# Padding the constants to 48 rows, loading c in 16 parts, and moving two small loads behind the first stage

## The diff under test

The array of constants is padded with zero rows from 34 to 48, and its transfer writes 48 partitions. `c` (1024 numbers, still to one partition) is described as 16 parts of 64. The load of `gbw` moves from behind the second `p1` piece to behind the first piece of the stage after (`ka` 0), and the load of `xo` from behind the last `p1` piece to behind the last `asc` piece, which is the last piece of the first stage.

```diff
+CONST_ROWS = 48
...
-            sp.dma_start(c_row, crow[None, :]).then_inc(c_in, 16)
+            sp.dma_start(c_row.rearrange("p (a b) -> p a b", a=16), crow.rearrange("(a b) -> a b", a=16)[None])\
+                .then_inc(c_in, 16)
             for n in range(after_q):
                 load(n)
-                if n == PLACE["p1", 1]:
+                if n == PLACE["asc", KT - 1]:
+                    sp.dma_start(xo, xo_in).then_inc(own_in, 16)
+                if n == PLACE["ka", 0]:
                     sp.dma_start(gbw, gbw_in).then_inc(gbw_sem, 16)
-                if n == PLACE["p1", KT - 1]:
-                    sp.dma_start(xo, xo_in).then_inc(own_in, 16)
...
-            act.dma_start(pt[0:N_B + 2, 0:TROW + 16], consts).then_inc(small_in, 16)
+            act.dma_start(pt[0:CONST_ROWS, 0:TROW + 16], consts).then_inc(small_in, 16)
...
-            "in_consts": np.concatenate([shape_constants(core), np.concatenate([a["rel_bias"], mixers])], axis=1),
+            "in_consts": np.concatenate([np.concatenate([shape_constants(core),
+                                                         np.concatenate([a["rel_bias"], mixers])], axis=1),
+                                         np.zeros((CONST_ROWS - N_B - 2, TROW + 16), np.float32)]),
```

## The program it belongs to

```python
def hybrid_layer(x, c, w_in, w_out, cmp_pe, cmp_w1, cmp_w2, w_ada, b_ada, ln_g, ln_b, rel_bias):
    shift, scl, gate = jnp.split(c @ w_ada + b_ada, 3, axis=-1)
    h = x * (1 + scl[:, None]) + shift[:, None]                  # x is 512 x 1024, c is 1024
    qa, ka, va, za, qb, kvb, gb, zb = jnp.split(h @ w_in, IN_OFFSETS, axis=-1)
    o_a = dilated_attention(heads(qa, H_A) * qscale, heads(ka, H_A), heads(va, H_A), rel_bias[:, :H_A].T)
    ...
    kc = compress(k_c, cmp_pe[0], cmp_w1[0], cmp_w2[0])
    vc = compress(v_c, cmp_pe[1], cmp_w1[1], cmp_w2[1])
    o_b = nsa_attention(q_b, kc, vc, k_s, v_s, k_w, v_w, jax.nn.sigmoid(gb), tbl_b)
    y = jnp.concatenate([o_a * jax.nn.silu(za), o_b * jax.nn.silu(zb)], axis=-1) @ w_out
    return layer_norm(ALPHA * x + (1 + gate[:, None]) * y, ln_g, ln_b)
```

## Where the time went without the edit

| what | before |
|---|---|
| median of 3 runs | 172.32 us (171.54 to 172.73) |
| profiled execution, slowest core (core 5) | span 169.8 us |
| spans of the 8 cores | 165.4 to 169.8 us |
| busy TensorE / VectorE / ScalarE | 153.6 / 101.5 / 65.9 us |
| moved by DMA | 41.77 MB, mean 246 GB/s |
| chain that ended last: TensorE / DMA / VectorE | 59% / 14% / 11% |

### Its profile

How to read it: one execution, slowest core, us unless ns; L and a number is a source line. 1 busy time by engine, 2 the same in 40 slices (tenths; PEclk the granted TensorE clock), 3 DMA queues, 4 the chain that set the end, 5 groups by cost and what they waited for, 6 DMA issues and landing times.

```text
span 169.8 us, 2380 instructions; the slowest of 8 cores (165.4 to 169.8 us)
## 1 busy us (share of the span) xinstructions
PE 153.6 (90%) x880; PEld 114.3 (67%) x880; DVE 101.5 (60%) x165; ACT 65.9 (39%) x102; POOL 49.5 (29%) x49
## 2 busy tenths in 40 slices
PE   6996989999999799999999992999996999999950
PEld 4555868888888578734788872889884645566730
DVE  0067567776682669650539489519999931483084
ACT  3205255335541572121890916130856411135200
POOL 6603031133202200704059599950560000000000
PEclk9999999999999999999999997599999999999995
DMA  5999999996999999991099999991999986810001
GB/s 49 283 255 280 319 322 383 317 312 269 374 264 331 307 343 339 312 274 29 0 294 314 316 299 317 307 374 31 335 377 287 346 284 215 263 52 4 0 0 62
DMA packets 13220, 41.77 MB, mean 246 GB/s; under 512 B 1636, under 2 KB 2148, under 8 KB 13208
## 3 DMA queue, kind: packets, MB, share of 16 engines
q1 hardware_dynamic: 12452, 40.39, 73.3%
q10 hardware_dynamic: 756, 1.22, 2.9%
HBM read 41.31 MB, written 0.30 MB: 245 GB/s over the span
## 4 chain that ended last, share of the span: by engine, by line
PE 59%; DMA 14%; DVE 11%; issue 7%; SPq 4%; ACT 3%; DVEq 0%; ACTq 0%
PE ps L926 12%; PE ps L972 9%; DMA tb<-in_stream 8%; PE ps L889 7%; PE ps L891 6%; PE ps L890 6%; DMA raw<-in_stream 5%; PE ps L922 5%; DVE c_bc L804 4%; PE ps L1204 3%; SPq L385 3%; PE ps L1045 3%; PE ps L1101 2%; ACT w_hi L507 2%; PE ps L1062 2%
## 5 line engine op out<-in xcount | busy, mean ns | idle before, releaser
L651 DVE TENSOR_TENSOR raw_lo<-raw,w_hi 128x1024 fp32r<-128x1024 f32 x10 | 15.8, 1582 | 16.5 <-ACT w_hi L507 16.4
L456 POOL TENSOR_TENSOR raw_lo<-raw,w_hi 128x1024 fp32r<-128x1024 f32 x8 | 20.3, 2559 | 17.2 <-ACT w_hi L507 17.2
L462 POOL TENSOR_TENSOR h_lo<-h_full,h_hi 128x512 fp32r<-128x512 f32 x8 | 10.4, 1294 | 42.2 <-ACT h_full L567 42.2
L521 ACT ACTIVATE lg<-lg,small 128x512 f32<-128x512 f32 x12 | 8.7, 722 | 29.4 <-DVE small L753 29.4
L507 ACT ACTIVATE w_hi<-raw 128x1024 fp32r<-128x1024 f32 x18 | 18.6, 1052 | 2.6 <-DMA raw<-in_stream 2.5
L972 PE MATMUL ps<-raw,ho 128*64 128x512 f32 x64 | 15.4, 603 | 0.0
L926 PE MATMUL ps<-h_hi,w_hi 128*128 128x512 f32 x48 | 13.6, 423 | 0.0
L804 DVE SCALAR_TENSOR_TENSOR c_bc<-raw,cols,c_bc 128x1024 f32<-128x1024 f32 x7 | 13.2, 1887 | 0.2
L889 PE MATMUL ps<-w_hi,h_hi 128*128 128x512 f32 x32 | 13.3, 416 | 0.0
L926 PE MATMUL ps<-h_lo,w_hi 128*128 128x512 f32 x48 | 13.2, 393 | 0.0
L891 PE MATMUL ps<-w_hi,h_lo 128*128 128x512 f32 x32 | 13.0, 406 | 0.0
(11 more groups left out here) (194 smaller groups left out, 318.2 us busy)
## 6 DMA issues: line engine op xcount, KB each, us to landing
raw<-in_stream SPq DMA_DIRECT2D x62, 512.0 KB, 8.3
before_kt<-in_stream SPq DMA_DIRECT2D x5, 512.0 KB, 10.6
tb<-in_stream SPq DMA_DIRECT2D x3, 512.0 KB, 15.4
raw<-in_stream SPq DMA_DIRECT2D x6, 256.0 KB, 12.6
tb<-bias_rows ACTq DMA_DIRECT2D x4, 272.0 KB, 8.8
before_kt<-in_stream SPq DMA_DIRECT2D x1, 256.0 KB, 10.7
tb<-in_stream SPq DMA_DIRECT2D x1, 256.0 KB, 13.3
lg<-in_xo SPq DMA_DIRECT2D x1, 256.0 KB, 6.6
```

Of the source, the lines that this page charges most:

```text
L456: nc.gpsimd.tensor_tensor(part(1, n), src, part(0, n).bitcast(F32), ALU.subtract).then_inc(lo_pool, 1)
L462: nc.gpsimd.tensor_tensor(hlv[:, k, :], h_full[:, SEQ * (k % 2):SEQ * (k % 2) + SEQ], hhv[:, k, :].bitcast(F32), ALU.subtract).then_inc(hl ...
L651: nc.vector.tensor_tensor(part(1, n), src, part(0, n).bitcast(F32), ALU.subtract).then_inc(lo_dve, 1)
```

## Expected

The first stage's transfers were taken to bound the kernel: some 2.5 us gained at the first transfer, perhaps 1.5 more at the second, 3.2 us of 4 counted as the slowest core decides, giving 169.1 us, range 166.6 to 172.0.

## Measured

Run time went down by 0.8%.

The changed kernel took 171.09 us (median of 20 runs) beside 172.27 us for the kernel before on the same chip: ratio 0.992, 95% interval 0.9893 to 0.9947. It is faster by 0.8%, less than half of the 1.9% that was forecast. The mean span of its eight cores is 166.6 us; that of the kernel before, in the runs beside the experiments, 167.8 us.

A forecast was written before the change was run, and what follows sets the result against it.

The forecast's parts named there:

- uneven constants hold the stage's first transfers back: First stage, transfers: an uneven split of the constants would put some engine 3 to 4 us behind the others.
- the division: First stage: 3.5 MB at about 300 GB/s should need about 12 us from 4 us, not last until 20.6 us.
- that transfer's 14.43 us: First stage, chain of waits: a stream transfer of 14.43 us, after which TensorE works almost without a gap.
- evening it out gives 2 us, and the second block 2.5 us: First stage: evened constants give an estimated 2 us at both transfers; with 96 KB and an issue less, 2.5 at the first.
- 256 KB and an issue less in front of the last piece give about 1.5 us more at the stage's end: Near the first stage's end: 256 KB (0.9 us) and 0.43 us of issue less before the second transfer; perhaps 1.5 us more.
- the overlap: Between the first stage's two transfers: TensorE sets the time, so gains partly follow each other, 2.5 us, perhaps 1.5 more.
- the 8.57 us transfer in the chain of waits: Near the first stage's end: the chain's second stream transfer, 8.57 us, counted as a place where the change gains.
- the gain lasts behind the stage: Behind the first stage: TensorE carries the chain, so most lasts; own columns about 1 us later, product needed about 15 us on.
- core 0's early constants stand for its early end: Core 0 against core 5: constants came 2.3 us sooner and it ended 4.2 us sooner, taken as support.
- a second clock drop in a stretch that TensorE sets: Earlier stages: a second drop like that near 119 to 127 us (some 3.4 us) would leave about 174 us; slower 0.05.

## Afterwards

### Why the time fell, and why by less than forecast

**The main cause.** The forecast was 169.1 us, 3.2 us less than before; the kernel took 171.09, 1.2 us less than the 172.27 beside it. That lies inside the forecast's range, which reached up to 172.0, but the outcome is the one, within 1%, that had a chance of only 0.15. The change shortens the first stage by 1.3 us (its end went from 62.3 to 61.0 us, mean of eight cores), and the rest of the kernel is as long as before, 105 us. Of the 1.3 us, 0.8 come up to the second of the stage's eight blocks, which starts on TensorE at 20.2 us and not at 21.0, and 0.5 behind it. Neither place had the time to give that was forecast: two of the 16 DMA engines stood 1.8 us behind the other fourteen, not 3 to 4, and behind the second block TensorE was busy already for 40.2 of 41.2 us (mean of eight cores), so that a sooner last transfer could save about 1.0 us at most. The gain is made of small parts. With both loads moved and the constants left at 34 rows the kernel had a ratio of 0.9933 to the kernel before, with the constants padded and nothing else changed 0.9966 (interval up to 1.0008), with everything 0.992. The stream itself became hardly faster: two neighbouring cores together moved 637 to 641 GB/s from 8 to 44 us before and 640 to 647 after.

**That uneven constants hold the stage's first transfers back: right in kind, too large in size.** The 34 rows did go to 2 engines and the 48 go to 16. That such a lag reaches the stage's end is shown by giving 34 packets more to each of two engines of the changed kernel: they fell 4.1 us behind, the second block started 3.6 us later and the stage ended 3.7 us later. But the lag there was to remove was 1.8 us, the prediction took 3 to 4. It came from dividing 3.5 MB by 300 GB/s, 11.7 us from the first bytes at 4 us, where the transfer that lets the second block start (its rows of `w_ada` for the scale) landed at 20.6 us on core 5, the slowest. On that core the fourteen other engines had landed at 18.7 us, and 4.1 MB had moved from 4 us on, at 279 GB/s. So the step that failed is the division, and with it that all of the rest was laid to the lag: of the 4.9 us between the 11.7 and the 16.6 that it took, 2.0 are bytes left out of the sum (4.1 MB instead of 3.5, at 300 GB/s), 1.0 is the rate, and 1.9 are the lag. Most of that transfer's 14.43 us was bytes, not a lagging engine.

**That evening it out gives 2 us, and the second block 2.5 us: it gave 0.8.** At the transfer that lets the second block start, the slowest engine came down to 0.4 us behind the third-slowest, 1.4 us of catching up, but the fourteen others took over the constants and finished 0.2 us later, although the gates' weights were out of their way. With their issue gone from in front of it, counted at 0.64 us, the transfer was issued 0.3 us sooner (5.6 against 6.0 us, means of eight cores). It landed 1.3 us sooner. Not all of that reached TensorE: on cores 1, 3, 4 and 7 VectorE was still at the first block and turned to the piece only 0.8 to 1.1 us after it had landed, while before the change it did so within 0.4 us on every core. Nor did the constants' own landing help further: on these four cores they now come by 6.2 to 6.6 us, but VectorE still starts its first reduction at 7.5 us, as it waits for `c` on all partitions, which the change did not bring any sooner. The second block went from 21.0 to 20.2 us.

**That 256 KB and an issue less in front of the last piece give about 1.5 us more at the stage's end: they gave about 0.6.** With the own columns' load alone moved the ratio is 0.9954 and the mean span 0.6 us shorter; the stage's last piece, the last `asc`, took 7.4 us from its issue to its landing instead of 8.1. With the whole change the last piece was issued 1.5 us sooner than before (44.3 against 45.7 us, means of eight cores), took 8.3 us and landed 1.3 us sooner. From the second block to the stage's end it took 40.8 us instead of 41.3. The step that failed is the overlap: the 8.57 us transfer in the chain of waits ran beside TensorE's work on earlier blocks, and TensorE's idle time between the second block and the stage's end was 1.0 us before and 0.7 after. The bytes and the issue were added in full where TensorE had only that 1.0 us of waits to lose.

**That the gain lasts behind the stage: right.** The rest of the span was 105.2 us before and 105.0 after, and the own columns' later load held nothing up: on core 6 their product is begun at 55.8 us, before the last block's first matmul at 56.6, and TensorE needs it at 70.9.

**That core 0's early constants stand for its early end: wrong.** Before the change core 0 got 288 GB/s in the first 20 us and its neighbour core 1 234. After it, it was the other way round (233 and 294), and core 1 ended its first stage at 59.2 us, core 0 at 61.7. What goes with a core's early end is its share of the pair's rate and not its constants: with the constants padded and nothing else changed, VectorE could start on them at 6.4 us on core 0 and at 8.1 on core 1, and yet core 0 had the lower rate (241 against 267 GB/s) and ended the stage 1.8 us later. Reading a difference between cores as the price of one load counted the whole share as the load's.

**The way the forecast could have failed the other way,** a second clock drop in a stretch that TensorE sets, isn't seen in the measured times: the mean granted clock over the cores of the timed runs was 0.972 in both. The drop that the prediction put at 119 to 127 us lies at 102 to 110 us in the trace of the kernel before (the 25th and 26th of 40 slices of 4.2 us); from 105 to 110 us the granted clock of core 5 was 0.50, its lower level, 1.2 of 2.4 GHz, after TensorE had been busy for 5.00 of 5 us from 95 to 100 us and for 1.62 of 5 us from 100 to 105:

```profile
PEclk9999999999999999999999997599999999999995
```

Nor did the clock lengthen what is behind the second block: before the change cores 1 and 2 had 0.85 and 0.83 of the clock in the first 20 us, and they took 40.4 and 40.9 us from the second block to the stage's end, no longer than cores 0, 3 and 5, which kept the full clock (40.8 to 42.6 us).

Two rules of the Trainium skill bear on this. The Trainium skill, page "DMA: Bandwidth & Descriptors", section "Why a DMA increments its semaphore by 16 and not by 1", says that a transfer issued by SyncE or ScalarE is split over the largest number of engines up to 16 that divides the slowest dimension of both its sides, and that only those engines report. The trace agrees: 34 rows gave 2 reporting engines, 48 gave 16. The page "HBM Reference" of the Trainium skill, section "Specifications (TRN2)", says that the two cores of a domain share its bandwidth, about 358 GB/s each when both stream. Sharing is what the trace shows: in each pair of neighbours one core is ahead and the other behind, and their sum is 637 to 647 GB/s, about 320 for one; the measured rate is the one that decides here.

### What to carry to other kernels

Before pricing a lagging engine, compare the landing of the slowest engine with that of the others in the same transfer, on every core: that difference (1.8 us here) is about the most that evening out can give, and the others pay part of it back. Before pricing a sooner transfer, add up how long the engine behind it sits idle in that stretch: here TensorE's 1.0 us, beside a transfer of 8.57 us in the chain. When a time is to be worked out from bytes, take all that the core moves until then, at its own rate in that stretch. And look whether a re-described load changes the number of packets at all: one that doesn't has done nothing.

### What the runs showed that was not expected

- Neighbouring cores split their rate unevenly at the start: from 8 to 12 us 368 and 253 GB/s before, 260 and 378 after. The core that starts ahead ends the stage up to 4 us sooner, and which of the two it is isn't fixed. With 1024 instead of 512 columns of each piece of `x` loaded the split was even (320 and 314); why, was not tried.
- A lag of two engines is not taken up by a stage that has idle transfers later: with 34 packets more on each of two engines of the changed kernel, 3.6 us at the second block were 3.7 us at the stage's end, though the DMA engines had a share of only 0.20 from 40 to 44 us on the slowest core. TensorE was busy all of these 4 us, and the buffers come free only as it uses them, so the lost time wasn't fetched back.
